# A two-block transformer on one core: expert weights loaded 2 MB at a time, the row gather turned round, and identity products in TensorE's waits

## The diff under test

The ring's 12 slots are used in pairs. Each load brings 2 MB: 256 rows of w1, of which a partition gets two neighbouring ones (16 KB in one piece), or 512 rows of w2, of which a partition gets four (16 KB too). What a product sums over is permuted alike: the picked rows and the activations are transposed in strides of 2 and 4, and the gains come in that order as the parameter `g_ffn_x`. The bias of the next expert is issued behind the first pair.

The gather now has the 0/1 matrix as the stationary operand and the rows as the moving one: four products of 512 columns. ScalarE copies the picked rows out of PSUM, TensorE transposes them in four blocks, and VectorE scales these. The scatter of an expert stands behind the up products of the next one.

`stay_busy(bank, n)` multiplies the identity with itself n times into a bank that nobody reads before it is written again. It stands at 13 places, around ten waits: 14 and 5 about the norm of memory attention, 11 and 5 about the softmax, 10, 6 and 11 about the norm and the router, 32 and 4 behind the experts, 4, 8, 11 and 6 in the second block (127 in all).

```diff
@@ -428,13 +431,14 @@
         U_RW, U_QK, U_VZ, U_OUT, U_PG, U_END = 1, 17, 25, 33, 41, 49
         USED_RW, USED_QK, USED_VZ, USED_GA, USED_GB = 17, 25, 33, 37, 41
         USED_PA, USED_UP, USED_PB, USED_OUT, USED_PG = 43, 44, 46, 54, 62
-        NPRE, PER = len(PRE), 12
+        NPRE, PER = len(PRE), 6
         MOE_END = NPRE + PER * N_EXP
-        assert PER == SLOTS and NPRE % PRE_SLOTS == 0
+        assert 2 * PER == SLOTS and NPRE % PRE_SLOTS == 0
         POST_SLOTS = (4, 5)
 
-        def moe_slot(j):
-            return j
+        def pair_slots(j):
+
+            return ring[:, 2 * SLOT * j:2 * SLOT * (j + 1)]
 
         def pre_loads(sl):
 
@@ -489,13 +497,16 @@
                     sp.wait_ge(s_w_rest, n - PRE_SLOTS + 1)
                 sp.dma_start(view(n % PRE_SLOTS, w), w).then_inc(s_slot_loaded[n % PRE_SLOTS], 16)
 
-            def load_up(e, j):
-                sp.dma_start(slot(moe_slot(j)), w1[bass.ds(e, 1), 128 * j:128 * j + 128, :]
-                             .rearrange("a p n -> p (a n)")).then_inc(s_slot_loaded[moe_slot(j)], 16)
-
-            def load_down(e, j):
-                sp.dma_start(tk(slot(moe_slot(j)), D), w2[bass.ds(e, 1), 256 * (j - 8):256 * (j - 8) + 256, :]
-                             .rearrange("a (k p) n -> p (a k) n", p=128)).then_inc(s_slot_loaded[moe_slot(j)], 16)
+            def up_rows(e, j):
+
+                return w1[bass.ds(e, 1), 256 * j:256 * j + 256, :].rearrange("a (p i) n -> p (a i n)", i=2)
+
+            def down_rows(e, j):
+
+                return w2[bass.ds(e, 1), 512 * (j - 4):512 * (j - 4) + 512, :].rearrange("a (p i) n -> p (a i n)", i=4)
+
+            def load_pair(e, j):
+                sp.dma_start(pair_slots(j), up_rows(e, j) if j < 4 else down_rows(e, j)).then_inc(s_slot_loaded[2 * j], 16)
 
             def load_bias(e):
                 sp.dma_start(b1_rows[0:33:32, :], b1[bass.ds(e, 1), :].rearrange("a (b n) -> (a b) n", b=2))\
@@ -505,24 +516,18 @@
             sp.wait_ge(s_pooled_ready, 4)
             load_bias(0)
             sp.wait_ge(s_ring_used, C_OUT)
-            load_up(0, 4)
-            load_up(0, 5)
-            for j in range(PRE_SLOTS):
-                sp.wait_ge(s_w_rest, NPRE - PRE_SLOTS + j + 1)
-                load_up(0, j)
+            load_pair(0, 2)
+            for j in range(2):
+                sp.wait_ge(s_w_rest, NPRE - PRE_SLOTS + 2 * j + 2)
+                load_pair(0, j)
             sp.wait_ge(s_ring_used, NPRE)
-            load_up(0, 6)
-            load_up(0, 7)
-            for j in range(8, PER):
-                load_down(0, j)
+            for j in range(3, PER):
+                load_pair(0, j)
             with sp.Fori(1, N_EXP) as e:
                 for j in range(PER):
-                    sp.wait_ge(s_ring_used, e * PER + (NPRE + j - SLOTS + 1))
-                    if j < 8:
-                        load_up(e, j)
-                    else:
-                        load_down(e, j)
-                    if j == 8:
+                    sp.wait_ge(s_ring_used, e * PER + (NPRE + j - PER + 1))
+                    load_pair(e, j)
+                    if j == 0:
 
                         load_bias(e)
 
@@ -590,6 +590,11 @@
                         t = transpose(ps[:, k, 128 * h:128 * h + 128], rows[:, h, 128 * k:128 * k + 128], ident)
                     if k % 4 == 3:
                         t.then_inc(s_norm_tr, 1)
+
+            def stay_busy(bank, n):
+
+                for _ in range(n):
+                    mm(PS[:, bank, 0:128], ident, ident, start=True, stop=True)
 
             def project_rows(bank, xT, k, w, first, last, n=2):
 
...
@@ -745,7 +750,9 @@
             dense_rows(C_OUT, 0, 4, 2, hT)
 
 
+            stay_busy(0, 14)
             transpose_halves(HN, 0, s_norm_rows, 7)
+            stay_busy(7, 5)
             dense_T(C_MQ, 0, 4, 3, hT)
 
             pe.wait_ge(s_memq_evac, 2)
@@ -799,12 +811,19 @@
             t.then_inc(s_gT_done, 1)
 
 
-            def gather():
-
-                for k in range(KT):
-                    for h in range(TH):
-                        t = mm(banks(0, 1, CAP)[:, k, :], HN[:, h, 128 * k:128 * k + 128], pick[:, h, :],
-                               start=k + h == 0, stop=k + h == KT)
+            def gather_rows():
+
+                for h in range(TH):
+                    for c in range(2):
+                        t = mm(PS[CAP * c:CAP * c + CAP, 0, :], pick[:, h, :], HN[:, h, 512 * c:512 * c + 512],
+                               start=h == 0, stop=h == 1)
+                return t
+
+            def turn_x():
+
+                for b in range(4):
+                    lo = 256 * (b // 2) + b % 2
+                    t = transpose(PS[:, 3, 128 * b:128 * b + 128], x_e[:, lo:lo + 255:2], ident)
                 return t
 
             def up_bias():
@@ -814,12 +833,14 @@
                         mm(PS[CAP * c:CAP * c + CAP, 2 + b, :], ones[32 * b:32 * b + 1, 0:CAP],
                            b1_rows[32 * b:32 * b + 1, 512 * c:512 * c + 512], start=True, stop=False)
 
-            def up(k):
-                w = slot(moe_slot(k))
-                for b in range(2):
-                    for c in range(2):
-                        t = mm(PS[CAP * c:CAP * c + CAP, 2 + b, :], xT_e[:, k, :],
-                               w[:, D * b + 512 * c:D * b + 512 * c + 512], start=False, stop=k == KT - 1)
+            def up(j):
+
+                w = tk(pair_slots(j), 2 * D)
+                for i in range(2):
+                    for b in range(2):
+                        for c in range(2):
+                            t = mm(PS[CAP * c:CAP * c + CAP, 2 + b, :], xT_e[:, 2 * (j % 2) + i, j // 2, :],
+                                   w[:, i, D * b + 512 * c:D * b + 512 * c + 512], start=False, stop=j == 3 and i == 1)
                 return t
 
             def turn_gpick():
@@ -828,18 +849,17 @@
                 return t
 
             def turn_act():
-                for b in range(4):
-                    t = transpose(PS[:, 1, 128 * b:128 * b + 128], act_e[:, 128 * b:128 * b + 128], ident)
+                for i in range(4):
+                    t = transpose(PS[:, 1, 128 * i:128 * i + 128], act_e[:, i:512:4], ident)
                 return t
 
             def down(n):
 
-                w = tk(slot(moe_slot(8 + n)), D)
-                for i in range(2):
-                    k = 2 * n + i
+                w = tk(pair_slots(4 + n), D)
+                for i in range(4):
                     for c in range(2):
-                        t = mm(PS[CAP * c:CAP * c + CAP, 0, :], actT[:, k % 4, k // 4, :],
-                               w[:, i, 512 * c:512 * c + 512], start=k == 0, stop=k == KT - 1)
+                        t = mm(PS[CAP * c:CAP * c + CAP, 0, :], actT[:, i, n, :],
+                               w[:, i, 512 * c:512 * c + 512], start=n + i == 0, stop=n + i == 4)
                 return t
 
             def scatter():
...
@@ -875,49 +893,62 @@
                         for c in range(2):
                             mm(PS[:, 4 + 2 * h + c, :], gT[0:N_EXP, 128 * h:128 * h + 128],
                                b2_all[0:N_EXP, 512 * c:512 * c + 512], start=True, stop=True)
+                else:
+
+                    pe.wait_ge(s_y_evac, e)
+                    scatter().then_inc(s_scattered, 1)
+                pe.wait_ge(s_gp_ready, e + 1)
+                turn_gpick().then_inc(s_gpt_done, 1)
+                pe.wait_ge(s_pe_ready, e + 2)
+                gather_rows().then_inc(s_gathered, 1)
                 pe.wait_ge(s_act_ready, e + 1)
                 pe.wait_ge(s_gpt_evac, e + 1)
                 turn_act().then_inc(s_actT_done, 1)
+                pe.wait_ge(s_rows_got, e + 2)
+                turn_x().then_inc(s_x_turned, 1)
                 pe.wait_ge(s_actT_evac, e + 1)
-                pe.wait_ge(s_xT_ready, e + 2)
-                for n in range(4):
-                    pe.wait_ge(s_slot_loaded[moe_slot(8 + n)], (e + (pre_loads(moe_slot(8 + n)) + 1)) * 16)
+                for n in range(2):
+                    pe.wait_ge(s_slot_loaded[8 + 2 * n], (e + (pair_loads(4 + n) + 1)) * 16)
                     down(n).then_inc(s_ring_used, 1)
-                pe.wait_ge(s_y_evac, e + 1)
-                scatter().then_inc(s_scattered, 1)
 
             expert_products(0, first=True)
             with pe.Fori(1, N_EXP) as e:
                 expert_products(e)
+            pe.wait_ge(s_y_evac, N_EXP)
+            scatter().then_inc(s_scattered, 1)
 
 
             pe.wait_ge(s_flag_ready, 1)
             over = pe.value_load(flag[0:1, 0:1], min_val=0, max_val=1)
             with pe.If(over > 0):
                 NB = N_BLK - 1
-                pe.wait_ge(s_gu_free, N_EXP + 1)
+                pe.wait_ge(s_xT_ready, N_EXP + 1)
                 with pe.Fori(0, N_EXP) as e:
                     pe.wait_ge(s_ov_loaded, (e + 1) * (16 * (PER + 1)))
                     for b in range(NB):
```

(74 more changed lines are left out.)

## The computation

```python
def expert_block(args):
    e, tok, g = args
    xb = hf[tok]
    gu = xb @ w1[e] + b1[e]
    gate = jnp.minimum(gu[:, :D_FF], SWIGLU_LIMIT)
    up = jnp.clip(gu[:, D_FF:], -SWIGLU_LIMIT, SWIGLU_LIMIT)
    act = (up + 1.0) * gate * jax.nn.sigmoid(SWIGLU_ALPHA * gate)
    return (act @ w2[e] + b2[e]) * g[:, None]
```

## The kernel as it stood

| what | number |
|---|---|
| median of three runs | 1623.31 us |
| profiled execution, its own time | 1619.92 us |
| its span in the trace | 1618.1 us |
| mean granted TensorE clock | 0.975 |
| PE busy, PEld busy | 92%, 54% |
| DVE, ACT, POOL busy | 28%, 21%, 4% |
| DMA traffic | 483.11 MB, mean 299 GB/s |
| end of the last expert's scatter | 1243.36 + 1.99 = 1245.35 us |

### One profiled run, no edit

How to read it: one execution, slowest core, us unless ns; L and a number is a source line. 1 busy time by engine, 2 the same in 40 slices (tenths; PEclk the granted TensorE clock), 3 DMA queues, 4 the chain that set the end, 5 groups by cost and what they waited for, 6 DMA issues and landing times.

```text
span 1618.1 us, 22461 instructions
## 1 busy us (share of the span) xinstructions
PE 1482.3 (92%) x9295; PEld 869.9 (54%) x9295; DVE 459.3 (28%) x669; ACT 346.9 (21%) x483; POOL 60.8 (4%) x63
## 2 busy tenths in 40 slices
PE   6998888999999999999999999999997989999997
PEld 6897775433433433433433433433433887887675
DVE  4474432111111111111111111111112556633465
ACT  5554431110110110110110110110113454300033
POOL 1220000000000000000000000000000112020000
PEclk9999987999999999999999999999999989999998
DMA  8536636999999999999999999999993433312332
GB/s 317 174 131 137 227 107 262 364 418 417 419 416 414 417 414 415 418 412 412 420 413 412 418 412 414 418 415 411 415 414 115 163 130 131 100 58 72 114 117 91
DMA packets 93152, 483.11 MB, mean 299 GB/s; under 512 B 8176, under 2 KB 9712, under 8 KB 59184
## 3 DMA queue, kind: packets, MB, share of 16 engines
q1 hardware_dynamic: 90368, 474.77, 74.0%
q0 software_dynamic: 1840, 6.05, 1.8%
q10 hardware_dynamic: 896, 1.57, 0.3%
HBM read 479.22 MB, written 3.15 MB: 298 GB/s over the span
## 4 chain that ended last, share of the span: by engine, by line
PE 73%; DMA 16%; ACT 4%; DVE 4%; issue 1%; SPq 1%; ACTq 0%; DVEq 0%
PE PS L821 28%; DMA cst<-in_b_expert_in_dram 14%; PE PS L806 7%; PE PS L1032 6%; PE PS L841 5%; PE PS L621 3%; PE PS L622 3%; PE PS L623 3%; PE PS L1064 3%; PE PS L627 2%; PE PS L814 2%; PE PS L628 2%; PE PS L629 2%; DMA ring<-in_w_mem_q_dram 2%; ACT big L1425 1%
## 5 line engine op out<-in xcount | busy, mean ns | idle before, releaser
L821 PE MATMUL PS<-ring,big 128*64 128x512 f32 x2048 | 448.1, 595 | 0.0
L821 PEld LDWEIGHTS PS<-ring,big 128*64 128x64 f32 x2048 | 144.5, 137 | 302.1 <-issue 302.1
L841 PE MATMUL PS<-ring,big 128*64 128x512 f32 x1024 | 228.1, 598 | 22.0 <-ACT big L1425 22.0
L1880 DVE TENSOR_SCALAR big<-PS 128x512 f32<-128x512 f32 x32 | 22.1, 692 | 793.7 <-PE PS L821 793.7
L841 PEld LDWEIGHTS PS<-ring,big 128*64 128x64 f32 x1024 | 71.0, 137 | 158.5 <-issue 128.9
L1419 ACT ACTIVATE big<-big 128x512 f32<-128x512 f32 x32 | 20.1, 630 | 556.5 <-DVE big L1880 556.5
L806 PE MATMUL PS<-big 128*128 128x64 f32 x1056 | 125.0, 278 | 0.6 <-DVE big L1867 0.6
L806 PEld LDWEIGHTS PS<-big 128*128 128x128 f32 x1056 | 123.8, 196 | 1.1 <-DVE big L1867 1.1
L1714 DVE TENSOR_TENSOR w_rest<-ring,w_high 128x1024 fp32r<-128x1024 f32 x49 | 68.1, 1395 | 66.6 <-ACT w_high L1269 66.5
L1693 DVE TENSOR_TENSOR w_rest<-ring,w_high 128x2048 fp32r<-128x2048 f32 x28 | 65.3, 2336 | 66.6 <-ACT w_high L1260 66.6
L849 PE MATMUL PS<-big 64*128 64x512 f32 x256 | 63.6, 615 | 22.3 <-ACT big L1428 22.3
(11 more groups left out here) (379 smaller groups left out, 1768.6 us busy)
## 6 DMA issues: line engine op xcount, KB each, us to landing
ring<-in_w_expert_in_dram SPq DMA_DIRECT2D x256, 1024.0 KB, 9.7
ring<-in_w_expert_out_dram SPq DMA_DIRECT2D x128, 1024.0 KB, 9.8
ring<-in_w_in_dram SPq DMA_DIRECT2D x32, 1024.0 KB, 5.0
ring<-in_w_mem_kv_dram SPq DMA_DIRECT2D x8, 1024.0 KB, 5.1
ring<-in_w_out_dram SPq DMA_DIRECT2D x8, 1024.0 KB, 4.9
ring<-in_w_mem_q_dram SPq DMA_DIRECT2D x4, 1024.0 KB, 26.3
ring<-in_w_mem_o_dram SPq DMA_DIRECT2D x4, 1024.0 KB, 7.9
ring<-in_w_ple_gate_dram SPq DMA_DIRECT2D x4, 1024.0 KB, 4.9
```

The source lines that it names most:

```text
L821: t = mm(PS[CAP * c:CAP * c + CAP, 2 + b, :], xT_e[:, k, :], w[:, D * b + 512 * c:D * b + 512 * c + 512], start=False, stop=k == KT - 1)
L841: t = mm(PS[CAP * c:CAP * c + CAP, 0, :], actT[:, k % 4, k // 4, :], w[:, i, 512 * c:512 * c + 512], start=k == 0, stop=k == KT - 1)
```

## Forecast, written ahead of the run

The prediction took the expert stage's DMA weight loads as the bound, with TensorE nearly as full. Its terms, 20 + 43 + 8 - 3 = 68 us off the kernel before, gave 1,556 us, range 1,532 to 1,600 us.

## Timing with the edit

The edit saved 3.1% of the run time.

The changed kernel takes 1572.2 us, the median of eight runs (1568.86 to 1573.77), against 1621.03 us for the kernel before in the same comparison: a ratio of 0.9694, 95% interval 0.9678 to 0.9710, so 49 us or 3% faster. The forecast was 1556 us within 1532 to 1600 us.

A forecast was written before the change was run, and what follows sets the result against it.

The forecast's parts named there:

- DMA sets the pace, TensorE only looks as full: Expert stage: weight loads take 30.3 us of a 30.4 us period; TensorE waits for a bias; its period falls to 27.3.
- Rows of 16 KB raise the rate to 434 GB/s, 29.0 us an expert, worth 43 us: Expert weight loads: 16 KB rows were estimated to save 1.4 us in each of 31 experts.
- The fixed cost of a piece: Weight loads: about 12 ns a row per DMA engine, from 308 ns for 8 KB and 160 ns for 4 KB.
- The forecast's own case of a rate that stays: Expert weight loads: if only the DMA rate stays at 415 GB/s, the time is near 1,598 us.
- The ends are worth 20 us alone: End of expert stage: TensorE would end some 10 us after the last load, worth about 20 us.
- its own numbers, 1,245 less 1,230: End of expert stage: loads all in flight at about 1,220 us, TensorE ending at 1,245, now some 10 after last load.
- The extra multiplications give back some 8 us: Waits, as at 258 to 270 us with clock 0.50: dummy products keep TensorE warm, giving back some 8 us.
- 2 MB slots might starve the queue: Expert loads: DMA queue starves at each refill, 2 us an expert; without rate gain 1,660 us; slower had chance 0.03.
- the rate's term: Expert weight loads: the higher DMA rate of 16 KB rows, 43 us over 31 experts.
- the ends: End of expert stage: TensorE finishing closer behind the last load, 20 us.
- the 3 us that it took off for coarser slots and late work: Deduction in the sum, 3 us: coarser load slots may cost a few us, and dummies push real work late.

## Looking back

### Why the prediction was right, and where its sum was off

**The largest part of the 49 us, some 22, came because one expert's loads became shorter, and they became shorter because the pieces that they move are longer.** With the same 2 MB loads cut into pieces of 8 and 4 KB the kernel took 1595.3 us; with pieces of 16 KB it took 1572.2 us. The period of an expert says the same, 30.42 us against 29.66 us. The rest: in the traces 13.2 us came from TensorE ending closer behind the last load, 9.9 us from the start of the expert stage, and 3.2 us from behind it.

Three kernels here moved pieces of 8 and 4 KB, and three moved pieces of 16 KB. Times in us:

| kernel | expert 1's last load has landed | loads of the 30 experts behind it | last scatter ends behind the last load |
|---|---|---|---|
| before: 1 MB loads, 8 and 4 KB | 310.8 | 912.2 | 22.3 |
| before, bias issued behind the first w1 slot | 314.1 | 913.1 | 6.7 |
| changed, but 8 and 4 KB in the 2 MB loads | 298.6 | 911.5 | 8.9 |
| changed, but old gather | 312.9 | 889.7 | 10.7 |
| changed, but no identity products | 311.1 | 889.6 | 9.2 |
| changed | 300.9 | 889.6 | 9.1 |

- *DMA sets the pace, TensorE only looks as full.* Right. TensorE's own period fell to 27.52 us (forecast 27.3), and the loop ran at the 29.66 us of the loads. With the old gather put back, which raised TensorE's period to 29.20 us, the stretch from expert 1 to the last scatter took 909.8 us against 908.2: the 1.7 us saved in each gather is worth almost nothing once the loads bind.
- *Rows of 16 KB raise the rate to 434 GB/s, 29.0 us an expert, worth 43 us.* The mechanism was right, and this is the term that was mis-sized: 12.58 MB in 29.66 us are 424 GB/s (428 by the windows of the trace), and the gain was 22 us. The fixed cost of a piece had been read from two windows of 2 us. On each of the 16 engines an expert is 64 pieces of 8 KB and 64 of 4 KB, or 48 of 16 KB; 80 fewer save 30.42 - 29.66 = 0.76 us, which is 9.5 ns a piece, where 12 was forecast. Worse, the forecast built the new period from the faster window, 426 GB/s, and not from the measured period of 30.4 us less 80 pieces, which even at 12 ns gives 29.4 us. In the trace after, where every expert load moves 16 KB pieces, windows of 2 us still scatter from 401 to 442 GB/s. The forecast's own case of a rate that stays, near 1,598 us, is what the kernel with short pieces did: 1595.3 us. Whether w1 or w2 gains more no run says.
- *The ends are worth 20 us alone.* The mechanism was right, the size too large. The forecast saw TensorE end some 10 us behind the last load, and it ended 9.1 us behind; but its own numbers, 1,245 less 1,230, give 15 us and not 20, and the trail shrank by 13.2 us. Before, the next expert's bias stood behind the first w2 slot in the queue; TensorE waited for it 28 times, 17.5 us in all, so it never used its distance to the loads, and at the end the whole 22.3 us counted. With nothing changed but the place of the bias in the queue, the kernel before gained 16.5 us. No run puts the bias back in the changed kernel, where the scatter and the waits for ScalarE's copies moved too.
- *The extra multiplications give back some 8 us.* Right: taken out, they cost 6 to 8 us (the spans of the two traces differ by 11.4 us). Nearly all of it is at the head: without them the first gather starts 7.1 us later and takes 3.68 us and not 1.94, and expert 1's last load has landed 10.2 us later, as late as in the kernel before. Of the 3.2 us behind the experts they explain 1.2; the kernel with only the bias moved, whose code is unchanged there, has 2.3 of them too, so the rest is no more than the difference between two executions.
- *2 MB slots might starve the queue.* They did not: the DMA share was 1.01 over 400 to 1150 us. Where the loads bound, 1 MB loads gave 30.43 us an expert (bias moved), and 2 MB loads with the same pieces 30.42.

The parts add up without the gather: 22 us for the pieces, 16.5 for the place of the bias and 6 to 8 for the identity products make 45 to 47 of 49 us, though the bias was measured in the kernel before and the others in the changed one, each to some 4 us. The sum of the forecast, 68 us, was 19 us too large: the rate's term by 21 and the ends by 7. Two smaller errors went the other way by luck: the head and what lies behind the experts gave 13 us in the traces where 8 were forecast, and the 3 us that it took off for coarser slots and late work were lost nowhere that shows.

The Trainium skill, "DMA: Bandwidth & Descriptors", section "Bandwidth", advises batching transfers to 1 MiB or more and puts the ceiling at about 435 GB/s. This case agrees with the ceiling: 424 GB/s by the period, 428 by the windows over 750 us, stay under it. Going from 1 MB to 2 MB with the pieces unchanged brought nothing that shows here.

### What to carry to other kernels

Where the loads bind, count the contiguous pieces each of them is cut into: permuting the summed dimension so that a partition takes neighbouring rows makes them longer at no cost in arithmetic. A small load that stands late in a queue of large ones can hold back an engine that has all its other data; issue it first. Size such a gain from whole periods, not from windows of 2 us, and credit a cheaper step on the other engine only up to where the loads bind.

### What the runs showed of the hardware that was not expected

- In a queue that was always full an expert's loads took 0.76 us longer in pieces of 8 and 4 KB than in pieces of 16 KB, about 9.5 ns for each of the 80 more pieces on a DMA engine. With the short pieces loads of 1 MB and of 2 MB took the same 30.4 us. Pieces of 16 KB ran in 2 MB loads only.
- The rate of a full queue is not the same through a run. In the kernel with short pieces TensorE waited for the loads in every period from 426.55 us on, and its period was 30.13 us up to 547.06 us and 30.42 us later on, with a DMA share of 1.02 in both stretches and 418 GB/s by the windows. What changed is open.
- The windows' DMA column ran ahead of the landings: in the changed kernel it has the loads end at about 1183 us, while the last one landed at 1190.5 us. Periods and landings are the safer measure of a rate.
- The head of the expert stage counts one for one, as the loads bind behind it and start when expert 0 frees its first slots. There the granted clock differed between kernels whose code was the same up to that point: the same identity products ahead of the first gather took 2.70 us in the changed kernel, 3.99 us with short pieces and 5.04 us with the old gather; the granted clock from 245 to 255 us was 1.00, 0.83 and 0.77 in the three, so that the first is the 2.4 GHz level throughout and the others fell to the 1.2 GHz level in part. In the last the clock had fallen already in the router products just before (2.65 us against 1.97). No run says what made the difference. The Trainium skill, "TensorE: Matmul & The Clock Gate", Part 1, says that the number of slow matmuls varies from run to run of one kernel; each kernel has one trace here, so no run shows that.
- A TensorE without a gap can lose the full clock too: in the changed kernel it was busy from 260.54 us on, and yet the second gather at 279.43 us took 3.59 us where others took 1.94, at a granted clock of 0.57 from 279 to 283 us. Just before it had done the eight records of the output bias, with 32 rows each; the same ones did not bring the clock down in the kernels without identity products and with short pieces (1.94 us).
